# Mixture of experts on one core: the next block's gather between this block's two layers, and a ring of nine homes

**Trace summary.** One profiled execution on the slowest core, in us unless ns is written; L12 is line 12 of the kernel. 1 busy time (PEld: TensorE's weight loads), 2 busy tenths in 40 slices (PEclk: granted clock), 3 DMA queues, 4 the chain that ended last, 5 costly groups with the idle time before them and its releaser, 6 DMA issues.

```text
span 2479.4 us, 35681 instructions
## 1 busy us (share of the span) xinstructions
PE 2362.2 (95%) x13360; PEld 1627.6 (66%) x13361; DVE 1400.1 (56%) x2688; ACT 1011.1 (41%) x1858; POOL 74.7 (3%) x125
## 2 busy tenths in 40 slices
PE   6999999999999999999989999999999889998999
PEld 3777854444444444444458888888888777876888
DVE  4688742222322222232257769886786677776785
ACT  3645531111111111111145555654555566674653
POOL 0000000000000000000000000000000111001000
PEclk8999999999999999999999999999999999999999
DMA  8764679999999999999976555555565655552553
GB/s 315 248 217 144 231 304 426 425 426 426 426 425 425 425 425 425 426 426 425 426 258 203 179 179 194 180 187 186 178 194 178 182 137 140 154 149 91 182 183 123
DMA packets 277971, 673.68 MB, mean 272 GB/s; under 512 B 8484, under 2 KB 236111, under 8 KB 244960
## 3 DMA queue, kind: packets, MB, share of 16 engines
q1 hardware_dynamic: 274656, 663.60, 70.6%
q0 software_dynamic: 3200, 8.53, 2.0%
HBM read 670.45 MB, written 1.12 MB: 271 GB/s over the span
## 4 chain that ended last, share of the span: by engine, by line
PE 83%; DVE 7%; ACT 5%; issue 3%; DMA 2%; DVEq 0%; ACTq 0%; SPq 0%
PE PS L371 26%; PE PS L1454 17%; PE PS L372 13%; PE PS L1476 9%; PE PS L1441 5%; PE PS L379 4%; PE PS L1428 2%; PE PS L380 2%; DVE WS L321 2%; DMA RING<-in_moe_w 1%; ACT WS L317 1%; DVE XG L1571 1%; PE PS L759 1%; DMA RAW<-in_w_ada 1%; PE PS L2057 1%
## 5 line engine op out<-in xcount | busy, mean ns | idle before, releaser
L371 PE MATMUL PS<-HN,WS 128*128 128x512 f32 x1952 | 701.6, 403 | 14.9 <-DVE WS L321 9.3
L321 DVE TENSOR_TENSOR WS<-RAW,WS 128x1024 fp32r<-128x1024 f32 (+1 forms) x452 | 540.6, 1204 | 134.1 <-ACT WS L317 128.8
L372 PE MATMUL PS<-HN,WS 128*128 128x256 f32 x1952 | 548.4, 281 | 0.0
L317 ACT ACTIVATE WS<-RAW 128x1024 fp32r<-128x1024 f32 (+1 forms) x452 | 463.1, 1035 | 83.8 <-PE PS L372 69.8
L1454 PE MATMUL PS<-RING,XG 128*64 128x512 f32 x2048 | 447.0, 594 | 12.1 <-DVE XG L1571 11.0
L371 PEld LDWEIGHTS PS<-HN,WS 128*128 128x128 f32 x1952 | 370.9, 190 | 109.0 <-DVE WS L321 11.5
L372 PEld LDWEIGHTS PS<-HN,WS 128*128 128x128 f32 x1952 | 372.4, 191 | 0.3
L1454 PEld LDWEIGHTS PS<-RING,XG 128*64 128x64 f32 x2048 | 148.9, 137 | 295.9 <-issue 292.3
L1577 DVE TENSOR_SCALAR GLU<-PS 128x256 f32<-128x256 f32 x64 | 27.2, 425 | 414.9 <-PE PS L1454 414.9
L371 PE MATMUL PS<-MI,WS 128*128 128x512 f32 x704 | 245.4, 395 | 0.0
L1476 PE MATMUL PS<-RING,AT 128*64 128x512 f32 x1024 | 226.8, 595 | 14.8 <-ACT AT L1350 14.8
(11 more groups left out here) (356 smaller groups left out, 2574.2 us busy)
## 6 DMA issues: line engine op xcount, KB each, us to landing
RING<-in_moe_w SPq DMA_DIRECT2D x192, 2048.0 KB, 22.4
RAW<-in_ffn_w_in SPq DMA_DIRECT2D x88, 1024.0 KB, 5.1
RAW<-in_attn_w_qkv SPq DMA_DIRECT2D x36, 1024.0 KB, 5.1
RAW<-in_ffn_w_out SPq DMA_DIRECT2D x32, 1024.0 KB, 5.0
RAW<-in_w_ada SPq DMA_DIRECT2D x24, 1024.0 KB, 7.8
RAW<-in_w_in SPq DMA_DIRECT2D x22, 1024.0 KB, 5.3
RAW<-in_ffn_w_out SPq DMA_DIRECT2D x16, 768.0 KB, 4.3
RAW<-in_conv_w_in SPq DMA_DIRECT2D x12, 1024.0 KB, 5.2
```

Of the source, the lines that this page charges most:

```text
L317: act_f(split_tile(0, n), raw_tile(n), ACT.Copy).then_inc(hi_done, 1)
L321: vec.tensor_tensor(split_tile(1, n), raw_tile(n), split_tile(0, n).bitcast(f32), ALU.subtract).then_inc(lo_done, 1)
L371: nc.tensor.matmul(both, hi[:, k, :], x2[:, :, kx, :], start=start, stop=False)
L372: ins = nc.tensor.matmul(half, lo[:, k, :], x2[:, 0, kx, :], start=False, stop=stop)
```

**Starting point.**

| What | Number |
|---|---|
| Time, median of 3 runs | 2487.15 us (2486.25 to 2487.68) |
| Profiled execution, first to last instruction | 2479.4 us |
| TensorE (PE) busy | 2362.2 us, 95% of the span |
| VectorE (DVE) busy | 1400.1 us, 56% |
| ScalarE (ACT) busy | 1011.1 us, 41% |
| First-layer products of the experts (L1454) | 447.0 us |
| Second-layer products of the experts (L1476) | 226.8 us |
| Gathers of the experts (L1441) | 121.1 us in 1024 products |
| Loads into the ring | 192 of 2048 KB, median 22.4 us from issue to landing |

**Task.**

```python
def moe_ffn(h, router_w, router_b, w1, b1, w2, b2):
    ...
    logits = (xt @ router_w + router_b).astype(jnp.float32)
    top_v, top_e = lax.top_k(logits, TOP_K)
    gates = jax.nn.softmax(top_v, axis=-1)
    ...
    def expert_block(args):
        xblk, e = args
        act = clamped_swiglu(xblk @ w1[e] + b1[e])
        return act @ w2[e] + b2[e]

    yb = lax.map(expert_block, (xb, blk_e)).reshape(P, D)
    yb = yb * g_buf[:, None].astype(yb.dtype)
    out = jax.ops.segment_sum(yb, tok_buf, num_segments=N + 1)[:N]
```

**Patch.** The gather of a block is taken from the head of the block and placed between the two layers of the block before it, ahead of `combine`; the first block's gather stands before the loop. It writes to bank 5 alone. For it VectorE must know the next block without knowing its expert: RANK now holds a slot number counted over all blocks (64 times the number of blocks before the expert is added by a product with ROW64), `select` takes for each token the number that lies in 1 to 64, if there is one, and then subtracts 64 from all. The gather is done for one block more than there are. The ring gets a ninth home, for which 4 KB and some moved buffers make room, the loop over experts is written out by three, with the last two experts behind it, and a ninth piece is loaded ahead of the first block, after the router's mask.

```diff
@@ -51,7 +51,7 @@
     f = np.float32
     ident = np.eye(P, dtype=f)
     before = np.triu(np.ones((P, P), f), 1)
-    slot = np.tile(np.arange(SLOTS, dtype=f), (P, 2))
+    slot = np.tile(np.arange(1, SLOTS + 1, dtype=f), (P, 2))
     small = np.concatenate([ident, before, slot], axis=1)
     q = np.arange(P)[:, None]
     c = np.arange(2 * P)[None, :]
...
@@ -1093,13 +1093,13 @@
     mixer()
-    RING_AT = [raw0, raw0 + 16 * KB, spare0, work0, work0 + 16 * KB, body0, body0 + 16 * KB, hn0]
+    RING_AT = [spare0, work0, work0 + 16 * KB, raw0, raw0 + 16 * KB, body0, body0 + 16 * KB, hn0, ub0]
     RING = [Region(at)(f"RING{p}", [4 * D]) for p, at in enumerate(RING_AT)]
     piece_loaded = [sem(f"piece_loaded{p}") for p in range(len(RING))]
     PIECES = 6
-    UNROLLED = 4
+    UNROLLED = 3
+    TURNS_E = NE // UNROLLED
     rw = Region(work0 + 32 * KB)
-    B1 = rw("B1", [FF])
     B1S = rw("B1S", [FF], f32r)
     H2K = rw("H2K", [TT, D])
     ACC = rw("ACC", [TT, D])
...
@@ -1148,7 +1151,9 @@
     H_TURNED = (0, 2, 1, 3)
     logits_bank = bank[5][:, 0:4 * NE].rearrange("p (t n) -> p t n", t=TT)
     COMB = (2, 3, 4, 7)
-    TURNED = (5, 1)
+    TURNED = (0, 1)
+    GATHERED = bank[5]
+    PICKED = 6
     class Blocks:
...
@@ -1182,51 +1187,57 @@
             sp.dma_start(RING[p][:, :].rearrange("p (k n) -> p k n", k=2), src).then_inc(piece_loaded[p], 16)
         def first(e):
-            return sp.value_load(NBI[0:1, ds(e + (NE - 1), 1)], min_val=1, max_val=4 * S // SLOTS * NE)
+            return sp.value_load(NBI[0:1, ds(e + NE, 1)], min_val=1, max_val=4 * S // SLOTS * NE)
         def second(e):
-            return sp.value_load(NBI[0:1, ds(e + (2 * NE - 2), 1)], min_val=1, max_val=2 * S // SLOTS * NE)
+            return sp.value_load(NBI[0:1, ds(e + 2 * NE, 1)], min_val=1, max_val=2 * S // SLOTS * NE)
         wor, woa, wout = (by_name[x] for x in ("wor", "woa", "wout"))
         sp.wait_ge(sem("a_biased"), 2 * HEADS)
         sp.wait_ge(sem("ada_taken"), 6)
-        load(0, 0, 2)
+        load(0, 0, 0)
         load_stream(sp, place_of["unit", wout.n0 + 2], place_of["unit", wout.n0 + wout.N - 2] + 1)
         sp.wait_ge(mm_done, wor.end[7])
         for r in range(4):
             sp.dma_start(B1[r * NE:(r + 1) * NE, :], A["moe_b1"][0][:, r // 2 * FF:(r // 2 + 1) * FF]).then_inc(sem("b1_loaded"), 16)
+        load(0, 0, 1)
+        sp.wait_ge(mm_done, woa.end[7])
+        load(0, 0, 2)
+        sp.wait_ge(lo_done, wout.n0 + wout.N)
         load(0, 0, 3)
-        sp.wait_ge(mm_done, woa.end[7])
         load(0, 0, 4)
-        sp.wait_ge(lo_done, wout.n0 + wout.N)
-        load(0, 0, 0)
-        load(0, 0, 1)
         sp.wait_ge(mm_done, wout.end[7])
         load(0, 0, 5)
         load(1, 1, 0)
         load(1, 1, 1)
+        sp.wait_ge(sem("mask_ready"), 1)
+        load(1, 1, 2)
         sp.wait_ge(sem("blocks_ready"), 1)
         def rest(e, g, start=0):
-            f1 = first(e)
-            if start < 2:
-                f2 = second(e)
+            f1 = first(e - 1)
+            if start < 3:
+                f2 = first(e - 2)
+                s2 = second(e - 2)
             for i in range(start, PIECES):
-                if i < 2:
-                    sp.wait_ge(sem("mm2_done"), f2 + i)
+                if i == 0:
+                    sp.wait_ge(sem("mm1_done"), f2 + 3)
+                elif i < 3:
+                    sp.wait_ge(sem("mm2_done"), s2 + (i - 1))
                 else:
-                    sp.wait_ge(sem("mm1_done"), f1 + (i - 2))
+                    sp.wait_ge(sem("mm1_done"), f1 + (i - 3))
                 load(e, g, i)
-        rest(1, 1, start=2)
+        rest(1, 1, start=3)
         rest(2, 2)
-        rest(3, 3)
-        with sp.Fori(1, NE // UNROLLED) as fours:
+        with sp.Fori(1, TURNS_E) as turn:
             for g in range(UNROLLED):
-                rest(fours * UNROLLED + g, g)
-        sp.wait_ge(sem("mm2_done"), second(NE) + 1)
-
-    def wait_piece(eng, fours, g, i):
+                rest(turn * UNROLLED + g, g)
+        for e in range(TURNS_E * UNROLLED, NE):
+            rest(e, e % UNROLLED)
+        sp.wait_ge(sem("mm2_done"), second(NE - 2))
+
+    def wait_piece(eng, turn, g, i):
         p, ahead = ring_place(g, i)
-        eng.wait_ge(piece_loaded[p], fours * (16 * PIECES * UNROLLED // len(RING)) + 16 * (ahead + 1))
+        eng.wait_ge(piece_loaded[p], turn * (16 * PIECES * UNROLLED // len(RING)) + 16 * (ahead + 1))
     def piece(g, i, k):
         return RING[ring_place(g, i)[0]][:, :].rearrange("p (k n) -> p k n", k=k)
...
@@ -1286,6 +1297,7 @@
         def pool(pool):
             pool.wait_ge(sem("ya_lo"), DC)
             nc.gpsimd.memset(YE[:, :], 0.0).then_inc(sem("y_ready"), 1)
+            nc.gpsimd.memset(ROW64[:, :], float(SLOTS)).then_inc(sem("row64"), 1)
             pool.dma_start(RTW[:, :, :], A["router_w"]).then_inc(sem("router_loaded"), 16)
             pool.dma_start(RTB[:, :], A["router_b"]).then_inc(sem("router_loaded"), 16)
             pool.dma_start(IOE[:, :], A["expert_no"]).then_inc(sem("router_loaded"), 16)
...
@@ -1406,10 +1418,16 @@
             pe.wait_ge(sem("mask_ready"), 1)
             nc.tensor.matmul(bank[6][0:1, 2 * NE:3 * NE], ONE[:, 0:1], MSK[:, 0, :], start=True, stop=False)
             nc.tensor.matmul(bank[6][0:1, 2 * NE:3 * NE], ONE[:, 0:1], MSK[:, 1, :], start=False, stop=True).then_inc(sem("route_pe"), 1)
-            nc.tensor.matmul(bank[4][:, 0:NE], BEFORE, MSK[:, 0, :], start=True, stop=True)
-            nc.tensor.matmul(bank[4][:, NE:2 * NE], BEFORE, MSK[:, 1, :], start=True, stop=False)
-            nc.tensor.matmul(bank[4][:, NE:2 * NE], ONE[:, :], MSK[:, 0, :], start=False, stop=True).then_inc(sem("route_pe"), 1)
-            keep_warm(pe, 3, 5)
+            ranks = bank[4][:, 0:TT * NE].rearrange("p (t e) -> p t e", t=TT)
+            nc.tensor.matmul(ranks, BEFORE, MSK[:, :, :], start=True, stop=False)
+            nc.tensor.matmul(ranks[:, 1, :], ONE[:, :], MSK[:, 0, :], start=False, stop=False)
+            keep_warm(pe, 2, 5)
+            pe.wait_ge(sem("row64"), 1)
+            pe.wait_ge(sem("before_ready"), 1)
+            last = nc.tensor.matmul(ranks, ROW64[0:1, :], NBF[0:1, 4, :].rearrange("p (t e) -> p t e", t=1).to_broadcast([1, TT, NE]),
+                                    start=False, stop=True)
+            last.then_inc(sem("route_pe"), 1)
+            keep_warm(pe, 1, 5)
             pe.wait_ge(sem("gat_ready"), 1)
             for tt in range(TT):
                 last = nc.tensor.transpose(bank[7][:, tt * P:(tt + 1) * P], GAT[:, tt, :], IDENT)
...
@@ -1430,23 +1448,25 @@
             pe.wait_ge(sem("blocks_ready"), 1)
             pe.wait_ge(sem("b1_split"), 3)
-            def expert(fours, g):
-                e = fours * UNROLLED + g
+            def gather(d):
+
+                pe.wait_ge(sem("p_ready"), d)
+                for k in range(DC):
+                    for tt in range(TT):
+                        last = nc.tensor.matmul(GATHERED[:, k * SLOTS:(k + 1) * SLOTS], H2K[:, tt, k * P:(k + 1) * P],
+                                                PSEL[:, tt, :], start=tt == 0, stop=tt == TT - 1)
+                last.then_inc(sem("xg_mm"), 1)
+
+            def expert(turn, g):
+                e = turn * UNROLLED + g
                 pe.wait_ge(sem("e_taken"), e + 1)
                 with pe.Fori(0, blocks.of(e)):
                     d = blocks.now()
-                    pe.wait_ge(sem("p_ready"), d)
-                    for k in range(DC):
-                        for tt in range(TT):
-                            last = nc.tensor.matmul(bank[4][:, k * SLOTS:(k + 1) * SLOTS], H2K[:, tt, k * P:(k + 1) * P],
-                                                    PSEL[:, tt, :], start=tt == 0, stop=tt == TT - 1)
-                    last.then_inc(sem("xg_mm"), 1)
-
                     for j in range(2):
                         nc.tensor.matmul(bank[j][:, :], EH[:, :], B1S[:, 512 * j:512 * (j + 1)], start=True, stop=False)
                     pe.wait_ge(sem("xg_ready"), d)
                     for q in range(4):
-                        wait_piece(pe, fours, g, q)
+                        wait_piece(pe, turn, g, q)
                         w = piece(g, q, 2)
                         order = [(k, j) for j in range(2) for k in range(2)] if q == 3 else [(k, j) for k in range(2) for j in range(2)]
                         for k, j in order:
...
@@ -1457,7 +1477,9 @@
                             if q == 3 and (k, j) == (1, 0):
                                 last.then_inc(sem("mm1_half"), 1)
                         last.then_inc(sem("mm1_done"), 1)
+                    gather(d + 1)
                     combine(d)
+                    pe.wait_ge(sem("pgat_ready"), d)
                     for tt in range(TT):
                         last = nc.tensor.transpose(bank[6][:, tt * P:(tt + 1) * P], PGAT[:, tt, :], IDENT)
                     last.then_inc(sem("pgt_mm"), 1)
...
```

(54 more changed lines are left out.)

**Predicted.** The prediction took weight transfers to bound the experts, so only the two ends count: -4.9 + 2 + 3.6, about +1 us, within noise, giving 2488 us, range 2482.5 to 2491.5.

**After the run.** About level: a run takes 0.24% more time than it did.

The kernel with the change takes 2490.69 us (median of 20 runs, 2482.57 to 2499.26); the kernel before, run beside it, 2486.27 us (20 runs, 2477.35 to 2490.36). The medians are 4.4 us apart, the means 6.1 us (2485.5 and 2491.6 us); the ratio, taken over all runs, is 1.0024 with a 95% interval of 1.0015 to 1.0033. It is read from one profiled execution of each kernel. The program behind this stage, which no edit touches, took between 1213.7 and 1222.9 us in these executions.

What follows compares the result with a forecast made beforehand.

Steps and rivals of the forecast that it cites:

- the ninth piece: Start, DMA engines nearly idle between 340 and 352 us: the ninth home lets one more piece load there, -4.9 us.
- a late start: First block: bias products wait for EH and a register load, moving the first product and every later transfer about 2 us later.
- the gather in the last block: Between the last block's layers, where nothing waits for weights: the gather for a block that doesn't exist adds some 3.6 us.
- the weights are the limit: Experts, 360 to 1260 us: an expert's pieces take about 29.6 us, TensorE's period is 28.8 us, so TensorE savings only become waiting.
- faster transfers would let the shorter blocks count: Rival: a deeper ring runs transfers up to 1% faster, so TensorE's shorter block counts: 9 us off, 2478 us; faster 0.14.

**Why the prediction was wrong.**

I forecast no measurable difference (+1 us, with a 77% chance of less than 0.2% either way); the kernel became 0.24% slower (0.15 to 0.33%), with a median of 2490.69 us against 2486.27 us. My sum was the ninth piece (-4.9 us), a late start (+2 us) and the gather in the last block (+3.6 us). These three terms were the right ones, but the late start was mis-sized, and a smaller term was missing; so the sum came out 4 us short. That the median still lies in the range I gave, 2482.5 to 2491.5 us, is not to its credit.

Two names are used below. The experts' stage is the stretch from the products of L872, the mixer's last statistics ahead of the experts, to the end of the last second-layer product. EH is the small matrix with which TensorE adds an expert's bias; VectorE makes it for each expert.

**The main cause.** The transfers of the weights decide when the stage ends, so the change's shorter block on TensorE is worth nothing, and its two ends count. Relative to the products of L872, the transfers start again 5.0 us later; the gather of a block that doesn't exist adds 3.7 us at the end; 4.9 us of transfer (2 MiB at 425 GB/s) are moved forward by the ninth piece. The stage grew by 5.1 us, from 945.1 to 950.2 us. Making the first expert's EH early brought it to 944.7 us, leaving out the last gather to 946.5 us, both to 941.1 us: with the two ends mended the change is 4.0 us faster than the kernel before.

**What held: the weights are the limit.** I read it from the DMA share of 1.01 at 425 GB/s and from the time to landing, which grew from 14.0 to 33.6 us in the kernel before. That TensorE gains nothing by shorter blocks was shown: with half of the bytes a block takes 28.80 us before the change and 28.52 us after it, while with whole pieces the last two blocks stand 29.58 us apart in both kernels, behind a wait for weights. In the kernel before it was a near thing: its stage was only 1.6 us longer with all bytes than with half of them, and TensorE waited for weights in the last two blocks alone; after the change it was 7.0 us longer, and TensorE waited in the last six. The Trainium skill ("DMA: Bandwidth & Descriptors", section "Where 436 GB/s comes from") gives 435 GB/s as the ceiling of the ports into SBUF; the 425 GB/s of this trace lie just below, and no run here went beyond in a longer stretch. For transfers between HBM and SBUF the same section of the Trainium skill names a lower limit of about 358 GB/s; these loads from HBM ran above it, and the measurement decides.

**What held: the end.** I took 3.6 us for the last gather on the path between the two layers; it measured 3.7 us (6.84 us to 10.55 us from the last first-layer piece to the second layer, and a stage that was 3.7 us shorter without it).

**The step that failed: the start, predicted 2 us late, measured 5.0 us.** I counted a register load and the bias products behind EH, and let every transfer follow the first product with XG. That product came 2.9 us later. From the end of EH to the bias products it was 1.20 us, as I had put down for the register load, but EH itself took 1.23 us instead of 0.29, and the bias products, at a lower clock, 1.12 us instead of 0.66; the first gather was done 0.5 us sooner. The remaining 2.1 us lie behind that product: the first home of the ring is freed by the products of the first piece, and these took 5.75 us instead of 3.69. Timeline of POOL and VectorE in the kernel after the change:

```profile
347.58 1.80 POOL L1308 MEMSET ACC<- 128x2048 f32 x1 [75.75 <-PE PS L1456]
347.62 0.69 DVE L1603 TENSOR_TENSOR XG<-PS,SH 128x512 f32<-128x512 f32 x1 [4.45 <-PE PS L1456]
348.23 1.23 DVE L1609 TENSOR_SCALAR EH<-HALVES,PICK 128x128 fp32r<-128x128 f32 x1
```

EH takes 0.29 us in the median of its 32 instances and 1.23 us in this one, beside GpSimd's clearing of ACC, and ends 0.1 us after it; made early, before that clearing starts, its longest instance is 0.29 us. In that kernel VectorE's next product, PGAT, runs into the clearing instead:

```profile
344.50 1.80 POOL L1308 MEMSET ACC<- 128x2048 f32 x1 [74.49 <-PE PS L1456]
...
345.74 0.71 DVE L1613 TENSOR_SCALAR PGAT<-SM,RKE,GTE 128x128 f32<-128x128 f32 x2 [0.58 <-issue]
```

The first of these two took 639 ns, where 344 ns is its median, and it too ended 0.1 us after the clearing. XG, which VectorE reads from PSUM, took 0.69 us beside the clearing as everywhere else.

What I missed altogether is the clock: TensorE was idle for 3.1 us while EH and the register load went on, the granted clock fell to 0.50, which is 1.2 GHz instead of 2.4, and the first block's 64 products took 16.00 us instead of 13.95. So the first home came free later still, and the transfers with it. The Trainium skill ("TensorE: Matmul & The Clock Gate", section "What's actually happening") says that the throttled clock is the default and that activity releases it; the trace agrees, with 0.50 behind the idle 3.1 us and 1.00 in all of that stretch once EH was early.

**A smaller miss: the ring runs dry once.** In the first blocks the ring still has no slack, and the gather between the layers leaves a longer time in which no piece is used up: from the last first-layer home to the first second-layer home of the first block it is 10.55 us (loads issued at 367.83 and 378.38 us), before the change 6.84 us (360.87 and 367.71 us). The transfers ran at 382 and 364 GB/s in the two stretches of 5 us from 375 to 385 us, a loss of 1.2 us; with the ninth piece held back until the first block, they ran at 442 and 423 GB/s there. So -4.9 + 5.0 + 3.7 + 1.2 = 5.0 us, against 5.1 us measured.

**The rivals.** That the blocks in between became slower falls: with both ends mended the stage is shorter than before. That faster transfers would let the shorter blocks count, the way in which I thought it might become faster, didn't happen: 425 GB/s before and after. Two things stay open. The clearing of ACC was never moved by itself, so that it holds up EH rests on the two products that ended just behind it and on no experiment of its own. And the lower clock lasted a shorter time in one run (14.98 us for the 64 products) than in others (16.00 us) after the same idle time; why, the runs don't show.

**What to carry to other kernels.**

Where weights stream without a break, as here, a stage lasts from the first transfer that waits for a freed buffer to the last landing, and then the work behind the last piece: ask of a change what it does to these two ends, and only then what it saves in a block. Moving the next block's work into this one adds a copy for a block that doesn't exist, right where nothing covers it; leave it out in the last one (3.7 us here). And what a loop's head gives to other engines should be made before the long wait ahead of the loop, not behind it (5.5 us here).

**What the runs showed of the hardware.**

A wait of 3.1 us on TensorE cost more than itself: with the clock at 0.50, the first 512-column products took 1116 ns instead of 592 ns. VectorE's small product from SBUF to SBUF (EH, 128 x 128, each row times one number) took 1.23 us instead of 0.29 us beside a GpSimd memset of 1.80 us. The Trainium skill ("SBUF — State Buffer", section "Who interferes with whom") describes ports that VectorE and GpSimd share under an exclusive lock for certain instructions; the trace fits this, since EH ended 0.1 us behind the memset.
